# Transfers of a mixture-of-experts layer: which groups get whole 3-MB loads

**Trace summary.** The page is one execution under the profiler, slowest core; times in us unless marked ns, Lnnn a source line. Parts: engine busy times, 40 slices in busy tenths (PEclk is TensorE's granted clock), DMA queues, the critical chain, the costliest instruction groups (busy, mean ns, idle before and its releaser), DMA issues.

```text
span 595.7 us, 8091 instructions
## 1 busy us (share of the span) xinstructions
PE 559.8 (94%) x3060; PEld 306.6 (51%) x3061; DVE 196.8 (33%) x522; ACT 147.9 (25%) x296; POOL 20.3 (3%) x78
## 2 busy tenths in 40 slices
PE   8999998999999999999999999999997999369994
PEld 6888774456454444445445444454543454124441
DVE  2347687757322522222122222222221222202212
ACT  5274247425211111111011111111110111101112
POOL 1013131000000000000000000000000000000000
PEclk9999999999999999999999999999998999879999
DMA  8996359908999999999999999999999999999994
GB/s 321 420 422 259 135 219 351 371 14 353 416 416 402 422 421 419 420 431 420 428 427 427 425 424 427 422 426 426 426 425 427 435 416 436 428 420 420 415 410 152
DMA packets 26775, 227.48 MB, mean 382 GB/s; under 512 B 3184, under 2 KB 3312, under 8 KB 7664
## 3 DMA queue, kind: packets, MB, share of 16 engines
q1 hardware_dynamic: 26592, 226.93, 91.8%
q10 hardware_dynamic: 144, 0.03, 0.0%
HBM read 225.90 MB, written 1.05 MB: 381 GB/s over the span
## 4 chain that ended last, share of the span: by engine, by line
PE 83%; DMA 10%; ACT 3%; DVE 2%; issue 1%; SPq 0%; DVEq 0%; ACTq 0%
PE ps L1703 31%; PE ps L1732 14%; PE ps L1669 9%; PE ps L1742 7%; PE ps L1454 7%; DMA cell_three<-in_w_e 5%; DMA cell_two<-in_w_e 5%; PE ps L1576 4%; PE ps L1471 4%; PE ps L1723 1%; PE ps L1461 1%; PE ps L1709 1%; DMA wA<-in_w_qk 1%; PE ps L1715 1%; PE ps L1535 1%
## 5 line engine op out<-in xcount | busy, mean ns | idle before, releaser
L1703 PE MATMUL ps<-cell_two,xg 128*64 128x512 f32 (+2 forms) x496 | 109.2, 612 | 18.3 <-DMA cell_three<-in_w_e 13.9
L1732 PE MATMUL ps<-cell_d,e_hT 128*64 128x512 f32 (+2 forms) x440 | 87.8, 597 | 1.7 <-DVE e_hT L1339 1.5
L1703 PE MATMUL ps<-cell_gu,xg 128*64 128x512 f32 (+2 forms) x416 | 78.2, 595 | 0.0
L1703 PEld LDWEIGHTS ps<-cell_two,xg 128*64 128x64 f32 (+2 forms) x496 | 34.7, 132 | 81.3 <-issue 81.3
L1336 DVE TENSOR_TENSOR e_h<-e_sg,ps 128x256 f32<-128x256 f32 x28 | 11.8, 421 | 184.1 <-ACT e_sg L854 184.1
L854 ACT ACTIVATE e_sg<-ps 128x256 f32<-128x256 f32 x28 | 10.7, 384 | 213.3 <-PE ps L1703 213.3
L1398 DVE SCALAR_TENSOR_TENSOR ylo<-ps,gslot,yhi 128x512 fp32r<-128x512 f32 x52 | 39.0, 751 | 72.6 <-ACT yhi L868 72.6
L1669 PE MATMUL ps<-pick,xhi 128*128 128x256 f32 x224 | 58.5, 300 | 0.3 <-DVE pick L1252 0.3
L1669 PE MATMUL ps<-pick,xlo 128*128 128x256 f32 x224 | 54.3, 281 | 0.0
L868 ACT ACTIVATE yhi<-ps,gslot 128x512 fp32r<-128x512 f32 x52 | 35.7, 687 | 69.8 <-PE ps L1732 69.8
L1669 PEld LDWEIGHTS ps<-pick,xhi 128*128 128x128 f32 x224 | 42.2, 189 | 19.9 <-issue 19.6
(11 more groups left out here) (319 smaller groups left out, 560.0 us busy)
## 6 DMA issues: line engine op xcount, KB each, us to landing
cell_two<-in_w_e SPq DMA_DIRECT2D x31, 2048.0 KB, 25.5
cell_d<-in_w_e SPq DMA_DIRECT2D x51, 1024.0 KB, 21.8
cell_gu<-in_w_e SPq DMA_DIRECT2D x48, 1024.0 KB, 14.9
cell_three<-in_w_e SPq DMA_DIRECT2D x9, 3072.0 KB, 22.7
wo<-in_w_out SPq DMA_DIRECT2D x1, 4096.0 KB, 13.6
wA<-in_w_qk SPq DMA_DIRECT2D x7, 512.0 KB, 10.9
wR<-in_w_rest SPq DMA_DIRECT2D x3, 1024.0 KB, 28.3
wV<-in_w_v SPq DMA_DIRECT2D x1, 2048.0 KB, 18.7
```

Of the source, the lines that this page charges most:

```text
L1703: last = mm(ps[side * w:(side + 1) * w, U, :], rows(k, slice(side * w, (side + 1) * w)), weight[:, k - k0, :], start=k == 0, stop=k == KD - 1)
L1732: last = mm(ps[side * w:(side + 1) * w, Y[half], :], e_hT[:, kk, side * w:(side + 1) * w], n[:, kk, half * 512:(half + 1) * 512], start=kk ...
```

**Old kernel.**

- median of 3 runs: 597.18 us (596.91 to 597.82)
- profiled execution, its own time: 597.62 us
- its span, first to last instruction: 595.7 us
- TensorE busy: 559.8 us (94%)
- bytes moved: 227.48 MB, mean 382 GB/s
- transfers of 3, 2 and 1 MB from the routed experts' weights: 9, 31 and 99

**Task.**

```python
    def add_expert(acc, params):
        wg, wu, wd, g = params
        hid = jax.nn.silu(t @ wg) * (t @ wu)
        return acc + g[:, None] * (hid @ wd).astype(jnp.float32), None

    routed, _ = lax.scan(add_expert, jnp.zeros((n_tok, d), jnp.float32),
                         (w_gate_e, w_up_e, w_down_e, gates.T))
    shared = (jax.nn.silu(t @ w_gate_sh) * (t @ w_up_sh)) @ w_down_sh
    return (routed + shared.astype(jnp.float32)).reshape(bsz, s, d).astype(xn.dtype)
```

**Modification.** Two things in how the parts of a group are chosen. Whole transfers may be used from group 14 on instead of group 16. And a quad behind group 20 (that is group 24) does not use them: its experts get joined transfers, then single ones for the down parts. Since each choice takes cells, the cells and the kinds of the transfers that follow are worked out anew.

```diff
-    STEPS, SHARED_AT, JOINED_FROM, WHOLE_FROM = KD // 2, 8, 8, 16
+    STEPS, SHARED_AT, JOINED_FROM, WHOLE_FROM = KD // 2, 8, 8, 14
...
         parts = ("both", "down") if JOINED_FROM <= g.index < NG - 1 and g.tile is None else ("low", "high", "down")
-        if WHOLE_FROM <= g.index < NG - 1 and g.tile is None:
+        if WHOLE_FROM <= g.index < NG - 1 and g.tile is None and not (g.n == 4 and g.index > 20):
             parts = ("whole",)
```

**Effect.** Run time stayed within half a per cent, up by 0.47%.

The changed kernel takes 600.14 us (median of 7 runs, 599.04 to 602.7), the one before 597.58 beside it (7 runs, 596.91 to 598.63). The ratio is 1.0047, 95% interval 1.0029 to 1.0065: slower by 2.8 us (1.7 to 3.9); the forecast was 2.0 slower. Run again beside the last experiments it gave 1.0028 (1.0011 to 1.0046), 1.7 us slower. Two executions, of 1470.22 and 944.78 us, lie far from all others of their kernels and count in no ratio.

The account below looks back on a forecast made before the run. The prediction took the transfer stream to set the end: 2.3 us (hole) - 0.6 (fewer transfers) + 0.3 (spread) = 2.0 us later, so 599.2 us from 597.18. The range was 596.8 to 601.2 us, with some 0.8 chance.

Parts of the forecast that it names:

- The bound: Whole kernel: the stream of transfers sets the end; a TensorE wait is only where it stands aside for the stream.
- Step 1: Weight stream: 8 pairs of joined and single transfers become one each, saving 0.07 us apiece, 0.6 us less.
- Step 2: Expert 31's transfer: its cells come free later, at group 12, so the queue runs dry; 2.3 us lost.
- Step 3: Sixteen DMA engines after the stop: levelling does not give the stop back; priced at 0.3 us more, range -1 to +1.
- Step 4: TensorE's waits move: 8.5 us ahead of group 20, 1.7 ahead of 24, 9.5 ahead of 25; nothing gained.
- Step 5: TensorE behind long waits: the lower clock costs 1.8 us each, but adds nothing at the end if the stream is late.
- A: Hole at expert 31 is filled or given back by levelling: about 597.4 us, no change to be told; chance 0.22.
- B: TensorE's waits ahead of groups 20 and 24 are real time, so the kernel gets faster: 587.3 us; chance 0.06.
- its variant: Each transfer pays 2.3 us of start inside the stream too, so 8 fewer give 578.8 us; chance 0.01.
- C: A second hole, at expert 33 or later, or late group 24 down halves: about 602.2 us; chance 0.09.
- fixed work: Behind the last landing: last eight matmuls, rounding, last scatter and stores, 9.5 us.

Follow-up runs that it names:

- experiment 2: Changed kernel with whole transfers from group 16 as before, leaving only the change to the quad behind group 20: 597.25 us, ratio 0.9992 to the kernel before.
- 5: Changed kernel with the low-order half of the scatters left out in groups 16 to 26: 598.91 us, ratio 1.0015 to the kernel before; again 599.44, 1.0020.
- experiment 9: Kernel before with joined transfers from group 5 and whole ones in groups 11, 12, 14, 15 and 17 to 26: 596.84 us, ratio 0.9973.
- experiment 4: Kernel before with one more wait, holding expert 31's joined transfer until group 12's second half is done: 602.57 us, ratio 1.0093.
- experiment 7: Changed kernel with expert 31's whole transfer held until TensorE's transposes of group 12 are done: 602.05 us, ratio 1.0062 to the kernel before.
- experiment 8: Kernel before in two versions: no whole transfers, 598.87 us, ratio 1.0013; 24 whole transfers, 596.61 us, ratio 0.9985.
- 1: Changed kernel with whole transfers from group 15 instead of 14: 596.39 us, ratio 0.9976 to the kernel before.
- 6: Changed kernel with the low-order half of the scatters left out in groups 1 to 11: 596.96 us, ratio 0.9981 to the kernel before.
- experiment 3: Kernel before with whole transfers from group 14 instead of 16, quads as before: 604.27 us, ratio 1.0123.

**Why the prediction held, and where it was off.**

**The bound.** That the stream of transfers sets the end, and a long wait of TensorE is mostly where it stands aside, is shown by experiment 2 (the 13.9 us wait gone, 3.5 us less waiting in all, at most 1.2 gained) and by 5 (10 us of work removed, 0.5 us gained, at most 1.9). It is not the whole truth. Before, TensorE is ready only 0.19 us ahead of the last landing; with fewer transfers (experiment 9) or a longer hole (4 and 7) its last matmuls wait for no landing at all. In all these the two paths end within 0.4 us of each other.

**Step 1, fewer transfers.** 0.07 us each agrees with experiment 8, which can't tell it from 0.02 or 0.12.

**Step 2, the hole.** Place and cause as forecast, shown by taking it away in two ways (experiments 1 and 6) and by making it where it had not been (4). Its size was the term off: 2.3 us expected, 3.3 to 3.4 measured (3.0 by the bytes in the second run). The landing ahead of it came 0.5 us sooner (332.4 for 332.9) and the issue 0.2 sooner (332.8 for 333.0), which makes 0.3 of the miss. The larger part, 0.7, is the idle start, taken as 2.3 us from a single transfer of 1 MB. Expert 31's whole one took 3.0, and 2.8 to 2.9 in the second run and in experiments 3 and 7; the joined one of 2 MB in experiment 4 took 7.4 where two such land 4.9 apart, 2.5 more.

**Step 3, the spread.** Little was given back. Each row sets the bytes missing against the last landing of the same profiled execution (586.2 before); the last column adds the 0.6 us that fewer transfers save.

| | hole by bytes, us | last landing later by | with the saving taken out |
|---|---|---|---|
| changed kernel | 3.3 | 2.5 | 3.1 |
| the same again | 3.0 | 2.1 | 2.7 |
| experiment 4 | 5.9 | 5.2 | 5.2 |
| experiment 7 | 5.7 | 5.1 | 5.7 |

So 0 to 0.7 us came back, not 2.3. Levelling does show right behind the hole: in experiment 4 the 96th megabyte lands at 333.7 + 11.4 = 345.1 for 340.3, only 4.8 us later for 5.9 us of missing bytes. At the end of the changed kernel the mean engine leads by 2.6 us again, where it was 2.3. These are single executions of each kernel. The 0.3 us that the prediction had added for the spread points the other way and is not shown.

**The sum.** By measured terms it is 3.3 - 0.6 = 2.7 us, against 2.8 (1.7 to 3.9), and 3.0 - 0.6 = 2.4 in the second run, against 1.7 (0.7 to 2.7). The forecast of 2.0 lies in both intervals, in part by luck: a hole taken too small stands beside an addition that is not shown.

**Step 4, the waits.** 8.2 for 8.5, 2.0 for 1.7 and 7.7 for 9.5 us. The miss at group 25 comes from step 5. The wait of 0.6 us ahead of group 15 the prediction did not list. The later landings behind the hole used up its cover: the wait is 0.4 with the 3.0 us hole of the second run and 2.9 with the 5.7 us one of experiment 7, and there is none in the kernel before.

**Step 5, the clock.** The prediction had it low behind the first and the last long wait alone. It fell behind the one of 2.0 us too, which made group 24 longer and group 25's wait shorter:

```profile
518.12 8.77 PE L1703 MATMUL ps<-cell_two,xg 128*32 128x512 f32 x64 [1.97 <-DMA cell_two<-in_w_e]
```
```profile
518.00:522.00 4.00, 3.88 (x24) 1.31 (x28) 0.47 (x3) 0.00 (x0) 0.00 (x0) 0.65 1.02 420
```

The granted clock there is 0.65 on average, so part of the stretch ran at the lower level, 1.2 GHz, and the 64 matmuls took 8.77 us where they take 7.07 behind the short wait ahead of group 15. In the second run of the changed kernel TensorE waits 1.1 us there, the granted clock stays at 1.00 and the 64 matmuls take 7.11. The 1.7 us were taken from the wait that follows, so they are not seen at the end.

**Rivals.** A is out: the first run (1.7 to 3.9 us slower) lies above the whole of its range, the second (0.7 to 2.7) above its 597.4, and experiment 4 loses more than 2.3 us given back would leave. B is out by 2 and 5, its variant by 8 (0.8 us for nine transfers more, not some 20). C did not happen in this kernel, but experiment 3 shows that it does one line away.

**Open.** Experiments 1 and 2 came out about 1 us faster than the sum gives (fewer transfers by 3 and more by 5 than before; -1.4 and -0.5 us measured against -0.2 and +0.4). Both have joined transfers in group 24 and TensorE early at the end, with a wait of 1.5 us for the last landing instead of 0.19. That earliness is worth little: in experiment 2 the last landing is where it was before (586.2) and the first of the stores leaves 1.0 us sooner (588.64 for 589.61), but the last copy of the result ends 0.15 us sooner alone (below; 590.31 + 0.69 = 591.00 before). The profiled spans differ by 2.2 us, so 2.0 of them lie in the stores behind that copy. That part takes 2.7 us here, 4.7 before and 5.0 in experiment 9. So the 9.5 us that the prediction calls fixed work behind the last landing are not fixed (7.3 here, 9.3 in the changed kernel), and whether the microsecond belongs to the edits or to the scatter of the stores stays open.

```profile
590.16 0.69 DVE L1407 COPY res<-ps 128x512 f32<-128x512 f32 x1 [0.75 <-PE ps L1742]
```

**What to carry to other kernels.**

Where one in-order queue feeds the whole kernel and is full, price an edit of its order by what it does to the queue's lead: compare the moment at which each transfer's cells come free with the moment at which the queue ahead of it runs out, less the time that an idle start takes. A larger transfer saves little per piece and is bound to the last of its cells to come free. The longest wait of the compute engine is the place to look at last: first see whether the last transfer is what the last instructions wait for.

**What the runs showed of the hardware beyond that.**

A transfer issued onto the idle queue took 3.0 us more than its place in the stream (10.3 for 7.3 us), while one fewer in a full queue saves about 0.07. For 2 MB the first figure was 2.5 and for 1 MB 2.3, one case each. And a wait of TensorE of 2.0 us was enough for a lower granted clock behind it, with 64 matmuls slowed from 7.07 to 8.77 us, as much as behind 8.2 us of waiting (8.66); a wait of 1.1 us at the same place left the clock at 1.00 (7.11). And behind a stop in the middle the sixteen DMA engines ended as far apart as without one (2.6 us from the mean to the last, 2.3 before).
